# Up projection of a decoder block: a pair's column blocks taken step by step through the seven products, operand sums on GpSimd, mix in five blocks

## The chip, the core and the metric

The kernel runs on one core of a Trainium2 chip. The metric is the device time of one execution in microseconds (us), lower is better. Engine names in the profile: PE is TensorE (matmul), PEld its weight load, DVE is VectorE, ACT is ScalarE, POOL is GpSimd, SP is SyncE, which issues the DMA transfers.

## What is computed

The reference is a whole decoder block on 2048 tokens and 1024 channels: an RWKV-7 branch and an S5 branch, merged by gates, then a gated MLP with a causal convolution. The change touches the merge and the first half of the MLP:

```python
y_b = z[..., :D_MODEL] * jax.nn.sigmoid(z[..., D_MODEL:])           # z = y_s5 @ w_glu
mix = (gates[..., :D_MODEL] * y_a + gates[..., D_MODEL:] * y_b) @ w_out   # y_a = y_rwkv @ w_branch
h = h + rms_norm(mix, norm_mix_post)
hn = rms_norm(h, norm_ffn_pre)
up = hn @ ffn_w_up                                  # 2048 x 1024 by 1024 x 5632
a = causal_dwconv(up[..., :D_FF], conv_w, conv_b)   # 3 taps over the tokens, D_FF = 2816
f = (gelu(a) * up[..., D_FF:]) @ ffn_w_down
h = h + rms_norm(f, norm_ffn_post)
```

All is float32. A product in full precision is made of three passes of TensorE: each operand is split into a high part (a rounded copy, type fp32r) and a low part (the rest), and high by high, low by high and high by low are added up in PSUM.

## The kernel before

The stages run one after the other. Four matter here: `branch_mix` ("mix", 1562 to 1850 us of the profiled execution), `token_projection` as "mixout" (the product with w_out and the two norms, 1850 to 2086), `ffn_up` ("up", 2086 to 3016) and `token_projection` again as "down" (to the end).

**The up stage** makes the product by Strassen's scheme in Winograd's form: seven products of quarters instead of eight. The quarters of x are A11, A21 (first half of the channels; first and second 512 tokens) and A12, A22 (second half of the channels). From them come S1 = A21 + A22, S2 = S1 - A11, S3 = A11 - A21 and S4 = A12 - S2. Of the weights of a pair of output tiles come T1, T2, the difference that takes B12's place, and T4 in the same way (`sums`, L2583 to L2588, four operations of VectorE). The seven products are P_1 (A11), P_2 (A12), P_6 (S2), P_5 (S1), P_7 (S3), P_3 (S4) and P_4 (A22), in this order. A product is 12 matmuls: four high by high (L2453), four low by high (L2456), four high by low (L2459).

The 2048 tokens are two phases of 1024, FIRST and SECOND. In each phase a loop goes over 11 pairs of FF tiles (`pair`). A pair has two parts: part 0 is `a`, which goes through the convolution and the GELU, part 1 is `b`, the factor behind it. Each part has its weights split for itself (`high` L2488 on ScalarE, `low` L2592 on VectorE, seven slots). TensorE goes unit by unit; a unit is a block of columns that passes through all seven products before the next begins. FIRST has three units (`a` columns 0 to 255, `a` 256 to 513, `b` 0 to 511; the two columns past 512 are the tokens before the phase's first, which the convolution needs), SECOND has two (`a` 512 columns, `b` 512). A unit uses three PSUM banks qa, qb, qc. Between products, ScalarE copies the running sums out of qa and qc (`copied` L2479: p1, u2, p5, u3) and TensorE waits for these copies before it adds on in the same bank: P_6 waits for p1, P_7 for u2, P_3 for p5, P_4 for u3. VectorE adds them up into `up_a_pre` (L2657, L2664, L2667), makes the three taps of the convolution for each of the two halves of tokens (L2686 and the two lines behind it) and, after the GELU on ScalarE (L2512), the four products of 512 columns with `b` (to L2722).

The parts of x are made where a phase begins: `x_sum` (L2604 to L2617) and `x_low` (L2624) on VectorE, `x_high` (L2508) on ScalarE, each for 4 x 512 (FIRST 4 x 514) columns, in the order written out. In the last pair of FIRST, SyncE issues sixteen loads of the second 1024 tokens' x (`load_rest` L2400) after the last P_1 and P_2, and the operands of SECOND are made then and between the pairs. SyncE also loads the weights of a pair by parts (`load_set` L2394, two loads of 1 MB) and stores a pair's `hidden` (L2426, one store of 1 MB).

**Mixout** loads x's first quarters and the first weight set for the up stage among its own loads (L2141, L2143); its matmuls have L2177.

**The mix stage** goes over eight output tiles; for each, six blocks of 344 columns (`N_BLOCKS`) of the a product, then six of the two GLU products (L1870), with two PSUM banks for the former and six for the latter. ScalarE makes the sigmoid (L1923), VectorE the products into `term` and `mixed` (L1939 to L1953).

Of the kernel before, what the change touches and what calls it, by code (L numbers as in the profile page):

```python
# [59 lines left out]
UP_ROW = 528  # L60
# [1708 lines left out]
def branch_mix(nc, name, sems, psum, ya_hi, ya_lo, a_first, yb_dram, w_tiles, gates, mix_out, weight, gate, raw_own, weight_loaded, gate_a_loaded, act_loaded):  # L1769
# [9 lines left out]
    with ExitStack() as ctx:  # L1779
# [5 lines left out]
        sig = sb("sig", [P, SLOTS, N_TOK], F32)  # L1785
        term = sb("term", [P, SLOTS, N_TOK], F32)
# [4 lines left out]
        HALF = N_BLOCKS // 2  # L1791
# [10 lines left out]
        A_BANKS, GLU_BANKS = 2, 6  # L1802
# [3 lines left out]
        def a_bank(n):  # L1806
            return GLU_BANKS + n % A_BANKS

        def glu_bank(n, j):
            return (2 * n + j) % GLU_BANKS  # L1810

        @block.sync
        def _(sp):
# [9 lines left out]
            def load_gate_a(m):  # L1823
                sp.wait_ge(a_mixed, m * N_BLOCKS + N_BLOCKS)
                sp.dma_start(gate[:, 0, :], gates[bass.ds(m, 1)].rearrange("o p t -> p (o t)")).then_inc(gate_a_loaded, 16)

            def load_gate_b(m, h):
                cols = slice(h * (T // 2), (h + 1) * (T // 2))
                sp.wait_ge(mixed_ready, m * N_BLOCKS + (h + 1) * HALF)
# [6 lines left out]
            def store(m, u):  # L1836
                sp.wait_ge(mixed_ready, m * N_BLOCKS + 2 * N_BLOCKS)
                sp.dma_start(mix_out[bass.ds(m, 1)].rearrange("o p t -> p (o t)"), mixed[:, u, :]).then_inc(stored[u], 16)
# [24 lines left out]
        def _(pe):  # L1863
            pe.sem_inc(a_done, SLOTS * N_BLOCKS)
            pe.sem_inc(glu_done, 2 * SLOTS * N_BLOCKS)
# [7 lines left out]
            def tile(m, i, u):  # L1873
                pe.wait_ge(split_hi, PIECES * m + 1)
                pe.wait_ge(split_lo, PIECES * m + 1)
                for n in range(N_BLOCKS):
                    pe.wait_ge(a_mixed, m * N_BLOCKS + n + N_BLOCKS - A_BANKS + 1)
                    cols = slice(a_first + n * N_TOK, a_first + (n + 1) * N_TOK)
                    product(psum[:, a_bank(n), 0:N_TOK], u, 0,
                            lambda k: ((w_hi, ya_hi[:, k, cols]), (w_hi, ya_lo[:, k, cols]), (w_lo, ya_hi[:, k, cols]))).then_inc(a_done, 1)  # L1880
                for n in range(N_BLOCKS):
                    cols = slice(n * N_TOK, (n + 1) * N_TOK)
                    pe.wait_ge(act_split_lo, (n + 1) * K4)
                    pe.wait_ge(split_hi, PIECES * m + PIECES)
                    pe.wait_ge(split_lo, PIECES * m + PIECES)
                    for j in range(2):
                        if j == 0:
                            pe.wait_ge(sig_ready, m * N_BLOCKS + n + 1)
                        else:
                            pe.wait_ge(za_used, m * N_BLOCKS + n + 1)  # L1890
                        product(psum[:, glu_bank(n, j), 0:N_TOK], u, 2 - j,
# [4 lines left out]
        def _(act):  # L1896
            act.sem_inc(sig_ready, 3)

            def split(m, u):
# [3 lines left out]
                act.wait_ge(glu_done, (m + 1) * 2 * N_BLOCKS)  # L1903
# [9 lines left out]
            def tile(m, i, u):  # L1913
# [4 lines left out]
                for n in range(N_BLOCKS):  # L1918
                    if isinstance(m, int) and m == 0 and n + 3 < N_BLOCKS:
                        split_activations(n + 3)  # L1920
                    act.wait_ge(glu_done, ((m + SLOTS) * N_BLOCKS + n) * 2 + 1)
                    act.wait_ge(za_used, m * N_BLOCKS + n + 2)
                    nc.scalar.activation(sig[:, n % 2, :], psum[:, glu_bank(n, 0), 0:N_TOK], ACT.Sigmoid).then_inc(sig_ready, 1)  # L1923
# [5 lines left out]
        def _(dve):  # L1929
            dve.sem_inc(za_used, 3)  # L1930
            dve.sem_inc(a_mixed, N_BLOCKS)
            dve.sem_inc(mixed_ready, N_BLOCKS)
# [14 lines left out]
            def tile(m, i, u):  # L1947
                dve.wait_ge(stored[u], 16 * i + 16)
                dve.wait_ge(gate_a_loaded, 16 * m + 16)
                for n in range(N_BLOCKS):  # L1950
                    cols = slice(n * N_TOK, (n + 1) * N_TOK)
                    dve.wait_ge(a_done, (m + SLOTS) * N_BLOCKS + n + 1)
                    nc.vector.tensor_tensor(mixed[:, u, cols], psum[:, a_bank(n), 0:N_TOK], gate[:, 0, cols], ALU.mult).then_inc(a_mixed, 1)  # L1953
# [3 lines left out]
                for n in range(N_BLOCKS):  # L1957
                    cols = slice(n * N_TOK, (n + 1) * N_TOK)
                    q = m * N_BLOCKS + n
                    if isinstance(m, int) and m == 0 and n + 3 < N_BLOCKS:  # L1960
                        split_activations(n + 3)
                    dve.wait_ge(gate_b_loaded[n // HALF], 16 * m + 16)
                    dve.wait_ge(glu_done, ((m + SLOTS) * N_BLOCKS + n) * 2 + 2)
                    dve.wait_ge(sig_ready, q + 1 + 3)
                    nc.vector.tensor_tensor(term[:, n % 2, :], psum[:, glu_bank(n, 1), 0:N_TOK], sig[:, n % 2, :], ALU.mult).then_inc(za_used, 1)
# [931 lines left out]
```

## Time and profile before

| | us |
|---|---|
| time, median of 3 runs | 3517.49 (3510.97 to 3517.65) |
| the profiled execution, its own time | 3515.69 |
| its span | 3513.9 |
| PE busy | 3208.3 (91%), mean granted clock 0.957 |
| PEld busy | 2850.7 (81%) |
| DVE busy | 1823.9 (52%) |
| ACT busy | 1204.1 (34%) |
| POOL busy | 121.3 (3%) |
| mix, 288 us | PE 275.1, DVE 130.9, ACT 52.5 |
| mixout, 236 us | PE 205.0, DVE 108.0, ACT 74.7 |
| up, 930 us | PE 872.0, DVE 644.9, ACT 393.1 |
| down, 498 us | PE 481.1, DVE 139.4, ACT 105.5 |

Busy times are those of the one profiled execution; an idle engine that nobody waits for costs nothing. The clock is the share of TensorE's full speed (2.4 GHz) that was granted, averaged over a stretch.

### The profile page before, as it was taken

How to read it: one execution, taken by the hardware profiler on the slowest of the kernel's cores; microseconds unless marked ns; L12 is line 12 of the kernel's file. 1: busy time of each engine (PE TensorE's matmuls, PEld its weight loads, DVE VectorE, ACT ScalarE, POOL GpSimd, SP SyncE). 2: the span in 40 equal slices, each digit the busy share in tenths (PEclk: the TensorE clock that was granted, in tenths of full speed). 3: DMA queues.
4: the chain of work that ended last, by engine and by line, in shares of the span. 5: the costliest groups of instructions: out<-in, count | busy, mean ns of one | idle time of the engine just before them, and what ended most of it. 6: DMA issues, size and time to landing. Idle time of an engine off the chain costs nothing. (4 is left out here: it accounts for less than half of the span.)

```text
span 3513.9 us, 70199 instructions
## 1 busy us (share of the span) xinstructions
PE 3208.3 (91%) x26794; PEld 2850.7 (81%) x26794; DVE 1823.9 (52%) x3270; ACT 1204.1 (34%) x1987; POOL 121.3 (3%) x126
## 2 busy tenths in 40 slices
PE   6999999999775888869998878999979999999998
PEld 6999999999754777759996757888858888788887
DVE  6566642222285566645434456766776776401433
ACT  5211123334373444442113334444443333311311
POOL 0000000000000222220000000000000000000000
PEclk8999999999887999979999989999989999999999
DMA  5233334333474334334326731221231222411432
GB/s 158 91 112 115 128 123 134 124 123 116 161 276 141 82 90 98 87 105 143 110 80 205 213 104 60 83 84 72 86 106 72 84 72 98 141 49 49 145 116 89
DMA packets 322659, 397.56 MB, mean 113 GB/s; under 512 B 134368, under 2 KB 263264, under 8 KB 311056
## 3 DMA queue, kind: packets, MB, share of 16 engines
q1 hardware_dynamic: 322576, 396.44, 35.7%
q8 instruction: 53, 0.87, 0.1%
q14 instruction: 30, 0.25, 0.0%
HBM read 252.97 MB, written 143.39 MB: 113 GB/s over the span
## 5 line engine op out<-in xcount | busy, mean ns | idle before, releaser
L434 PE MATMUL psum<-x_hi,proj_w_hi 128*128 128x344 f32 x1632 | 534.3, 327 | 4.4 <-DVE proj_w_lo L521 4.4
L434 PE MATMUL psum<-x_lo,proj_w_hi 128*128 128x344 f32 x1632 | 524.5, 321 | 0.0
L434 PE MATMUL psum<-x_hi,proj_w_lo 128*128 128x344 f32 x1632 | 523.3, 321 | 0.0
L2453 PE MATMUL psum<-up_x,up_w_hi 128*128 128x512 f32 (+2 forms) x1540 | 353.6, 352 | 57.4 <-ACT up_p L2479 50.5
L2459 PE MATMUL psum<-up_x,up_w_hi 128*128 128x512 f32 (+2 forms) x1540 | 352.1, 351 | 3.0 <-DVE up_x L2624 3.0
L2456 PE MATMUL psum<-up_x,up_w_lo 128*128 128x512 f32 (+2 forms) x1540 | 351.8, 351 | 0.0
L2453 PEld LDWEIGHTS psum<-up_x,up_w_hi 128*128 128x128 f32 x1540 | 259.5, 190 | 100.3 <-issue 52.7
L434 PEld LDWEIGHTS psum<-x_hi,proj_w_hi 128*128 128x128 f32 x1632 | 309.3, 190 | 5.8 <-issue 4.4
L434 PEld LDWEIGHTS psum<-x_lo,proj_w_hi 128*128 128x128 f32 x1632 | 309.0, 189 | 1.3
L434 PEld LDWEIGHTS psum<-x_hi,proj_w_lo 128*128 128x128 f32 x1632 | 308.7, 189 | 0.0
L2459 PEld LDWEIGHTS psum<-up_x,up_w_hi 128*128 128x128 f32 x1540 | 259.0, 189 | 44.2 <-DVE up_x L2624 3.5
L2456 PEld LDWEIGHTS psum<-up_x,up_w_lo 128*128 128x128 f32 x1540 | 259.2, 190 | 40.7
L2177 PE MATMUL psum<-down_w_hi,down_a_hi 128*128 128x512 f32 x704 | 274.9, 391 | 8.8 <-DVE down_w_lo L2321 7.2
L2177 PE MATMUL psum<-down_w_lo,down_a_hi 128*128 128x512 f32 x704 | 274.4, 390 | 0.0
L2177 PE MATMUL psum<-down_w_hi,down_a_lo 128*128 128x512 f32 x704 | 274.4, 390 | 0.0
L2177 PEld LDWEIGHTS psum<-down_w_hi,down_a_hi 128*128 128x128 f32 x704 | 132.5, 188 | 37.7 <-issue 7.6
L2177 PEld LDWEIGHTS psum<-down_w_lo,down_a_hi 128*128 128x128 f32 x704 | 132.6, 188 | 27.5
L2177 PEld LDWEIGHTS psum<-down_w_hi,down_a_lo 128*128 128x128 f32 x704 | 132.4, 188 | 27.5
L2271 DVE TENSOR_TENSOR down_a_lo<-down_a_raw,down_a_hi 128x1408 fp32r<-128x1408 f32 x32 | 51.9, 1622 | 196.4 <-ACT down_a_hi L2209 192.6
L2488 ACT ACTIVATE up_w_hi<-up_weight 128x512 fp32r<-128x512 f32 x176 | 110.2, 628 | 111.6 <-PE psum L2459 111.6
L2592 DVE TENSOR_TENSOR up_w_lo<-up_t_sums,up_w_hi 128x512 fp32r<-128x512 f32 x132 | 89.1, 688 | 93.1 <-ACT up_w_hi L2488 93.1
L498 ACT ACTIVATE proj_mixed<-psum 128x344 f32<-128x344 f32 x96 | 43.9, 457 | 268.6 <-PE psum L434 268.5
(341 smaller groups left out, 5703.1 us busy)
## 6 DMA issues: line engine op xcount, KB each, us to landing
up_weight<-in_w_up_sets SPq DMA_DIRECT2D x44, 1024.0 KB, 5.0
scratch_hidden<-up_hidden SPq DMA_DIRECT2D x22, 1024.0 KB, 4.7
down_a_raw<-scratch_hidden SPq DMA_DIRECT2D x32, 704.0 KB, 6.2
proj_area<-scratch_s_tab SPq DMA_DIRECT2D x32, 608.5 KB, 3.8
scratch_s_tab<-proj_area SPq DMA_DIRECT2D x16, 1089.0 KB, 4.3
proj_weight<-in_w_in_tiles SPq DMA_DIRECT2D x34, 512.0 KB, 4.1
scratch_gates<-proj_mixed SPq DMA_DIRECT2D x16, 1032.0 KB, 4.0
chunk_pre<-scratch_roles SPq DMA_DIRECT2D x128, 128.0 KB, 2.7
```

The source lines that it names most:

```text
L434: mm = nc.tensor.matmul(psum[:, bank(v, n), 0:N_TOK], w[:, v, k, :], x[:, k, cols], start=(k == 0 and w is w_hi and x is x_hi), stop=(k == ...
L498: nc.scalar.activation(mixed[:, v, n * N_TOK:(n + 1) * N_TOK], done, ACT.Sigmoid).then_inc(evacuated, 1)
L2177: mm = nc.tensor.matmul(psum[0:n, 2 * u + h, :], a[:, u, k, 0:n], w[:, k, h * HALF:(h + 1) * HALF], start=(k == 0 and a is a_hi and w is w ...
L2271: nc.vector.tensor_tensor(a_lo[:, u, :, 0:n], (a_raw if n == P else a_meta)[:, :, 0:n], a_hi[:, u, :, 0:n].bitcast(F32), ALU.subtract).the ...
L2453: nc.tensor.matmul(out, w_hi[:, j, k, :], x_hi(phase, j)[:, k, cols], start=opens and k == 0, stop=False, skip_group_check=True)
L2456: nc.tensor.matmul(out, w_lo[:, j, k, :], x_hi(phase, j)[:, k, cols], start=False, stop=False, skip_group_check=True)
L2459: mm = nc.tensor.matmul(out, w_hi[:, j, k, :], x_lo(phase, j)[:, k, cols], start=False, stop=closes and k == K4 - 1, skip_group_check=True)
L2488: nc.scalar.activation(w_hi[:, j], weight_of(part, j), ACT.Copy).then_inc(w_hi_ready, 1)
L2592: V.tensor_tensor(w_lo[:, j], weight_of(part, j), w_hi[:, j].bitcast(F32), ALU.subtract).then_inc(w_lo_ready, 1)
```

## The change

In `ffn_up` the order of loops is turned: a pair goes through seven steps (P_1, P_2, P_6, P_7, P_4, P_5, P_3), and in each step all units of the pair, of both parts, pass through that product. A turn is called q = 2 x step + part, 0 to 13; the weights have seven slots for both parts together (q % 7), and `high` and `low` on ScalarE and VectorE run seven turns ahead. Each unit has two PSUM banks: `a_bank` for P_1, P_6, P_7 and P_4, copied out by ScalarE after each, and `c_bank` for P_2, and for P_5 and P_3. There is no copy of P_5: VectorE adds it and P_3 straight from the bank to what has been copied (`added`), and P_3 waits for `c22_done`. VectorE's other work has fixed places among the turns: the taps of half 0 at q=9 and of half 1 at q=12, the weight sums of the next pair at q=9, 10 and 11, the product with `b` of half 0 at q=11 and of half 1 at q=1 of the next pair, 1024 columns each.

The sums S1 to S4 are made on GpSimd. High and low parts of x go, product by product, to buffers that a product before has released (`HI_AT`, `LO_AT`, `RAW_AT`), spread over the turns of the first pair of FIRST, the last of FIRST and the first of SECOND. The two extra columns stand ahead of the 512 and no longer behind them, and a row has 516 columns in place of 528. Weights are loaded in halves (m1, m2) for both parts, four loads of 512 KB for a pair; each half of `hidden` is stored by itself. Mixout loads both parts of the first weight set. The mix stage has five blocks (416, 416, 416, 408, 408) in place of six of 344, four GLU banks in place of six, and `sig` does the work of `term`.

```diff
-UP_ROW = 528
+UP_ROW = 516
...
-        sig = sb("sig", [P, SLOTS, N_TOK], F32)
-        term = sb("term", [P, SLOTS, N_TOK], F32)
+        sig = sb("sig", [P, SLOTS, 416], F32)
...
+        WIDTHS = (416, 416, 416, 408, 408)
...
-        A_BANKS, GLU_BANKS = 2, 6
+        A_BANKS, GLU_BANKS = 2, 4
...
-                    act.wait_ge(za_used, m * N_BLOCKS + n + 2)
+                    act.wait_ge(mixed_ready, m * NB + n + NB - 1)
...
+            for half in range(2):
+                sp.sem_inc(stored[half], 16)
+
+            def pair(phase, m, first, last):
...
+                if not final:
+                    sp.wait_ge(w_lo_ready, 14 * g + 4)
+                    sp.wait_ge(t_ready, 8 * g + 8)
+                    load_m(0, after, m1_loaded)
...
+                if last and phase == FIRST:
+                    sp.wait_ge(product_done[P_1], units_before(SECOND, 0))
+                    load_rest(A11)
+                    load_rest(A21)
...
+            def pair(phase, m, first, last):
+                g, u0, n = pair_of(phase, m), units_before(phase, m), n_units(phase)
+                for step in range(7):
+                    for v, part, c0, c1 in units(phase):
...
+                        freed, count = ((c21_done, u + 1 - n + 3), (c12_done, u + 1 - n + 3), (p1_copied, u + 1), (u2_copied, u + 1),
+                                        (u3_copied, u + 1), (c11_done, u + 1), (c22_done, u + 1))[step]
...
+                        pe.wait_ge(freed, count)
+                        pe.wait_ge(w_hi_ready, 14 * g + q + 1)
+                        pe.wait_ge(x_hi_ready[step], phase + 1)
...
+            for op in (O_S1, O_S2, O_S3, O_S4):
+                x_sum(FIRST, op)
+            for op in (O_S3, O_S1, O_S2, O_S4):
+                x_sum(SECOND, op)
...
+            low(0, 0)
+            x_low(FIRST, O_A11)
+            low(0, 1)
+            low(0, 2)
+            sums_12(0, 0)
+            x_low(FIRST, O_A12)
+            low(0, 3)
+            sums_12(0, 1)
+            low(0, 4)
+            low(0, 5)
+            x_low(FIRST, O_S2)
+            sums_34(0, 0)
+            sums_34(0, 1)
+            low(0, 6)
...
+                    if step == P_2:
+                        added(phase, m, step, part, first_half, 0, p1_copied, c11_done)
+                    if step == P_5:
+                        added(phase, m, step, part, second_half, 1, u3_copied, c22_done)
+                    if step == P_3:
+                        added(phase, m, step, part, first_half, 1, u2_copied, c12_done)
+                    if not (final and q >= 7):
+                        low(g if q < 7 else g + 1, (q + 7) % 14)
+                    if q == 1 and not (first and phase == FIRST):
+                        gated(g - 1, 1, u0)
+                    if q == 9:
+                        conv(phase, m, 0)
+                        if not final:
+                            sums_12(g + 1, 0)
+                    if q == 10 and not final:
+                        sums_12(g + 1, 1)
+                    if q == 11:
+                        gated(g, 0, u0 + n_units(phase))
+                        if not final:
+                            sums_34(g + 1, 0)
+                            sums_34(g + 1, 1)
+                    if q == 12:
+                        conv(phase, m, 1)
+                    if first and phase == FIRST:
+                        for at, op in ((4, O_S3), (6, O_A22), (7, O_S1), (8, O_S4)):
+                            if q == at:
+                                x_low(FIRST, op)
+                    if last and phase == FIRST and q == 13:
+                        x_low(SECOND, O_A11)
+                    if first and phase == SECOND:
+                        for at, op in ((1, O_A12), (3, O_S2), (5, O_S3), (6, O_A22), (7, O_S1), (8, O_S4)):
+                            if q == at:
+                                x_low(SECOND, op)
```

## Rows read from the trace of the kernel before

**Rows 1.** Windows: stretch (us), busy by engine, clock, DMA share, GB/s.

```profile
2008.00:2014.00 6.00, 0.00 (x0) 0.00 (x0) 1.12 (x1) 2.18 (x4) 0.00 (x0) 0.50 0.95 343
2086.00:3016.00 930.00, 871.97 (x4620) 746.77 (x4620) 644.94 (x935) 393.10 (x639) 0.00 (x0) 0.97 0.22 78
2592.00:2594.00 2.00, 2.00 (x6) 1.59 (x5) 2.00 (x5) 0.00 (x0) 0.00 (x0) 0.50 0.00 0
2600.00:2700.00 100.00, 100.00 (x434) 81.08 (x433) 70.56 (x101) 40.07 (x66) 0.00 (x0) 1.00 0.21 74
```

**Rows 2.** Timeline, TensorE, units of the first phase: start, us, instruction [wait].

```profile
2158.29 0.64 PE L2453 MATMUL psum<-up_x,up_w_hi 128*128 128x256 f32 x4
...
2202.18 0.71 PE L2453 MATMUL psum<-up_x,up_w_hi 128*128 128x256 f32 x4 [0.61 <-ACT up_p L2479]
...
2209.31 0.65 PE L2453 MATMUL psum<-up_x,up_w_hi 128*128 128x258 f32 x4
...
2219.40 1.09 PE L2453 MATMUL psum<-up_x,up_w_hi 128*128 128x512 f32 x4
...
2238.86 0.64 PE L2453 MATMUL psum<-up_x,up_w_hi 128*128 128x256 f32 x4
```

**Rows 3.** Timeline, ScalarE, the table load ahead of the copy of P_1.

```profile
2240.54 1.28 ACT L2479 ACT_TABLE_LOAD   x1 [0.79 <-PE psum L2459]
```

**Rows 4.** Timeline, TensorE, the two long waits of the up stage.

```profile
2120.00 1.19 PE L2453 MATMUL psum<-up_x,up_w_hi 128*128 128x256 f32 x4 [21.75 <-ACT up_p L2479]
...
2589.24 2.05 PE L2453 MATMUL psum<-up_x,up_w_hi 128*128 128x512 f32 x4 [23.22 <-ACT up_p L2479]
```

**Rows 5.** Timeline, all engines, from a product's end to the low part.

```profile
2983.75 1.09 PE L2453 MATMUL psum<-up_x,up_w_hi 128*128 128x512 f32 x4
...
2984.45 0.62 ACT L2488 ACTIVATE up_w_hi<-up_t_sums 128x512 fp32r<-128x512 f32 x1
...
2985.10 0.69 DVE L2592 TENSOR_TENSOR up_w_lo<-up_t_sums,up_w_hi 128x512 fp32r<-128x512 f32 x1 [2.04 <-ACT up_w_hi L2488]
```

**Rows 6.** Timeline, VectorE, low part, edge copy, taps of two halves, weight sums.

```profile
2220.53 0.69 DVE L2592 TENSOR_TENSOR up_w_lo<-up_t_sums,up_w_hi 128x512 fp32r<-128x512 f32 x1 [0.85 <-ACT up_w_hi L2488]
2221.14 0.16 DVE L2679 COPY up_edge<-up_a_pre 128x4 f32 x1
2221.50 0.81 DVE L2686 TENSOR_SCALAR up_hidden<-up_a_pre,cols_sb 128x1024 f32<-128x1024 f32 x1 [0.20 <-DVE up_edge L2679]
...
2225.09 0.81 DVE L2686 TENSOR_SCALAR up_hidden<-up_a_pre,cols_sb 128x1024 f32<-128x1024 f32 x1
...
2228.68 0.68 DVE L2583 TENSOR_TENSOR up_t_sums<-up_weight 128x512 f32<-128x512 f32 x1
...
2230.01 0.69 DVE L2586 TENSOR_TENSOR up_weight<-up_weight 128x512 f32<-128x512 f32 x1
```

**Rows 7.** Tile views of up_a_pre and up_x: count, ns shortest/median/longest, stretch; forms.

```profile
L2664 DVE TENSOR_TENSOR up_a_pre<-psum,up_u x33: 415/425/692, 2127.5 to 2992.3; 128x256 f32<-128x256 f32 x22, 128x512 f32<-128x512 f32 x11
...
L2624 DVE TENSOR_TENSOR up_x<-up_x_raw,up_x x14: 2284/2294/2302, 2089.7 to 2588.5; 128x2056 fp32r<-128x2056 f32 x7, 128x2048 fp32r<-128x2048 f32 x7
```

**Rows 8.** Timeline of GpSimd and VectorE together, and VectorE's line L1519 as a whole.

```profile
1297.33 1.27 POOL L1750 TENSOR_TENSOR chunk_flat<-chunk_flat,chunk_post 128x512 f32<-128x512 f32 x1 [9.64 <-ACT chunk_flat L1648]
1298.03 0.86 DVE L1519 TENSOR_TENSOR chunk_m<-chunk_m,chunk_decay 128x256 f32<-128x256 f32 x1
...
L1519 DVE TENSOR_TENSOR chunk_m<-chunk_m,chunk_decay x32: 424/426/935, 1137.0 to 1540.1; 128x256 f32<-128x256 f32 x32
```

**Rows 9.** Timeline, VectorE, the last product of the up stage.

```profile
3014.54 0.69 DVE L2722 TENSOR_TENSOR up_hidden<-up_hidden,psum 128x512 f32<-128x512 f32 x1 [0.29 <-PE psum L2459]
```

**Rows 10.** Timeline, TensorE, a wait in mixout and one in the mix stage.

```profile
2014.16 0.80 PE L2177 MATMUL psum<-mixout_w_hi,mixout_a_hi 128*128 128x512 f32 x1 [9.93 <-DVE mixout_a_lo L2271]
...
1582.11 0.43 PE L1870 MATMUL psum<-rwkv_y_hi,mix_w_hi 128*128 128x344 f32 x1 [2.79 <-DVE mix_mixed L1953]
```

**Rows 11.** DMA issues, 2000 to 2060: times, KB each, us from issue to landing.

```profile
up_weight<-in_w_up_sets SPq DMA_DIRECT2D x1, 1024.0 KB, 7.7
```

More of the change, by code:

```diff
@@ L2350, in ffn_up @@
         block = ctx.enter_context(nc.Block())
         FF_PAIRS, LAST = M_FF // 2, M_FF // 2 - 1
-        EDGE = CONV_W - 1
         FIRST, SECOND = range(2)
         REST = 16 * (UP_COLS // P)
-        A11, A21, A22, A12 = range(4)
-        RAW_AT = {FIRST: 0, SECOND: 4}
-        PLACE = {FIRST: (2, 3, 5, 4, 0, 1, 6), SECOND: (5, 4, 1, 0, 2, 3, 6)}
-        OP_A11, OP_A12, OP_S2, OP_S1, OP_S3, OP_S4, OP_A22 = range(7)
-        P_1, P_2, P_6, P_5, P_7, P_3, P_4 = range(7)
-        x_hi = lambda phase, op: x_space[2 * PLACE[phase][op]]
@@ new lines, in ffn_up @@
+        A11, A21, A12, A22 = range(4)
+        O_A11, O_A12, O_S2, O_S3, O_A22, O_S1, O_S4 = range(7)
+        P_1, P_2, P_6, P_7, P_4, P_5, P_3 = range(7)
+        RAW_AT = {FIRST: (12, 10, 13, 9), SECOND: (0, 1, 2, 3)}
+        HI_AT = {FIRST: (0, 2, 4, 6, 8, 10, 13), SECOND: (1, 8, 9, 10, 11, 12, 13)}
+        LO_AT = {FIRST: (1, 3, 5, 7, 9, 11, 12), SECOND: (0, 2, 5, 6, 3, 4, 7)}
+        QUARTER = {O_A11: A11, O_A12: A12, O_A22: A22}
+        x_hi = lambda phase, op: x_space[HI_AT[phase][op]]
@@ L2490, in x_high @@
             def x_high(phase, op):
-                n = width_of(phase)
-                last_units = units_before(SECOND, 0)
                 if phase == SECOND:
-                    quarter = {OP_A11: A11, OP_A12: A12, OP_A22: A22}.get(op)
-                    if quarter is not None:
-                        act.wait_ge(rest_loaded[quarter], REST)
-                    held = {OP_A11: P_6, OP_A12: P_5, OP_S2: P_3, OP_S1: P_7, OP_A22: P_4}.get(op)
+                    if op in QUARTER:
+                        act.wait_ge(rest_loaded[QUARTER[op]], REST)
@@ new lines, in x_high, with copies @@
+                nc.scalar.activation(x_hi(phase, op)[:, :, used(phase)], source_of(phase, op)[:, :, used(phase)], ACT.Copy).then_inc(x_hi_ready[op], 1)
+            def copies(phase, m, step, part, into, free, copied):
+                for v, _, c0, c1 in of_part(phase, part):
+                    act.wait_ge(product_done[step], units_before(phase, m) + v + 1)
+                    act.wait_ge(*free)
+                    late = into is second_half
+                    s0 = max(c0, EDGE) if late else c0
+                    half = {P_1: 0, P_6: 1, P_7: 1, P_4: 0}[step]
+                    nc.scalar.activation(into(part, half, s0, c1), psum[:, a_bank(v), s0 - c0:c1 - c0], ACT.Copy).then_inc(copied, 1)
@@ L2573, in _ @@
             V = nc.vector
[L2574 to L2582 removed]
+            for half in range(2):
+                dve.sem_inc(b_used[half], 1)
+                dve.sem_inc(conv_done[half], 1)
@@ new lines, in added @@
+            def added(phase, m, step, part, into, half, copied, done):
+                for v, _, c0, c1 in of_part(phase, part):
+                    u = units_before(phase, m) + v
+                    s0 = max(c0, EDGE) if into is second_half else c0
+                    dve.wait_ge(product_done[step], u + 1)
+                    dve.wait_ge(copied, u + 1)
+                    dst = into(part, half, s0, c1)
+                    V.tensor_tensor(dst, psum[:, c_bank(v), s0 - c0:c1 - c0], dst, ALU.add).then_inc(done, 1)
```

642 lines of the change are left out of this document (283 added, 359 removed).

## The prediction

> **What bounds the kernel now.** First the busy times by stage. The up stage is 930 us long, TensorE works in 872 of them, and from 2600 to 2700 it has not one gap, with the full clock granted [rows 1]. So in this stage time follows TensorE: only what makes it wait, or makes a matmul longer, counts. Then TensorE's timeline. A pair of the first phase lasts (2238.86 - 2158.29)/2 = 40.29 us. Its work is 84 matmuls of 256 columns (117.5 ns apart), 84 of 258 (10.09 us, 120.1 ns) and 84 of 512 (19.46 us, 231.7 ns), 39.42 us in all; the other 0.87 hangs on the wait of 0.61 for the copy of P_1 [rows 2], which ScalarE makes only after a table load of 1.28 [rows 3]. A pair of the second phase is 168 x 0.2317 = 38.93 and waits for nothing. Two long waits are left: 21.75 us in the first pair and 23.22 where the phases meet, both behind the chain of operands on VectorE [rows 4]. With the slow clock behind them and the small waits that is about 60 us, the most that the edit of the up stage could return.
>
> **Up stage, steady pairs.** The number of matmuls and columns does not change (units of 258, 256 and 512). The copy of P_1 now has the other units between itself and its reader, so the 0.87 goes. What is late next: P_3 adds to the bank of P_5, so it waits until VectorE has read P_5 out of it (c22_done). TensorE reaches P_3 of a unit one step after it began P_5: 5.63 us (5.56 in the second phase). VectorE comes to that add only behind the turn q=9, in program order. Counted from the moment when P_4 ends and P_5 begins: 1.35 us to the low part of w (copy, high part, low part [rows 5]); 0.61 for that low part, 0.36 from the edge copy to the first tap, 3.59 for the three taps of one half, 1.33 for two sums of weights [rows 6]. That is 7.24. Then the add itself, 0.42 for 256 columns [rows 7] or 0.69 for 512, and 0.06 to wake TensorE: 7.7 and 8.0. It waits 7.7 - 5.63 = 2.1 us in a pair of the first phase, 8.0 - 5.56 = 2.4 in one of the second. VectorE then is some 8 us late at the pair's end, and catches up by P_2 or P_6 of the next, where only two or three low parts and an add are asked of it; so nothing adds up. Queued behind it are ScalarE's GELU and, one pair later, nothing that TensorE needs sooner. Nine middle pairs of the first phase: 9 x (2.1 - 0.87) = +11. Nine of the second: 9 x 2.4 = +22. The last pair has no weight sums and does its taps before P_5 begins: 0.
> The other queues have room. VectorE has 14 low parts, 8 weight sums, 9 adds, 6 taps and 2 products of 1024 columns in a pair, about 29 us of 41. ScalarE loses the copy of P_5 and the table loads. SyncE issues four loads of 512 KB and two stores of 512 KB for two loads and one store of 1 MB; the later weights are asked for at 22 us of a pair (after the low part of q=6), and 5 us later they are there, before VectorE wants them at 33.
>
> **GpSimd and VectorE.** A sum of 128x2056 on GpSimd is not in the trace; 128x512 took 1.27 us, so four times that is 5.1, and 4.7 if 0.1 of it is fixed. I take 4.8, the four sums of a phase 19.2. More telling: an operation of VectorE with both inputs in SBUF that takes 0.42 us took 0.86 when it began under a GpSimd sum. It began at 1298.03, the sum ended at 1298.60, and it ended 0.29 after that [rows 8]: as if it had stood still until the sum was over. I take it so: each GpSimd sum stops low parts, weight sums and taps for its whole time, but not adds from PSUM.
> The Trainium skill (SBUF — State Buffer, the section "Who interferes with whom") states this as a rule, an exclusive lock of a shared port pair, and the trace agrees. Its page GPSIMD Engine Reference (Elementwise) gives 4497 ns for 2048 elements; by it the four sums would take 1 us less.
>
> **First pair.** VectorE has to do, until the weights of P_7 are split, seven low parts (4.2), eight weight sums (5.1) and three low parts of x (3 x 2.3 [rows 7]) = 16.2, GpSimd 19.2, and x_low of S2 must wait for the last sum. One after the other they end at 0.2 + 35.4 = 35.6 after the stage's start. Four low parts, three adds and x_low of S3 follow: P_7 can go past its high parts at 42. P_4, P_5, P_3 and the rest of P_7 are 4.7 + 16.9, VectorE's two extra x_lows make the P_3 wait 3.4 and P_4's 0.6: the pair ends at 67 to 68 us after 2086.6. Now it ends at 2158.29, that is 71.7 [rows 2]. Term: -3.5. Without any blocking VectorE is bound only by S4 at 19.5, P_7 goes on at 31 and the pair ends at 56: -15.5.
>
> **Where the phases meet.** Clock zero is the start of the last pair. Sixteen loads are issued after P_1 and P_2 and land by 26. The first GpSimd sum begins at 22.8, when P_7 releases its buffer. The four come between the low parts of q=7 to 9 and the taps, so the adds of P_5 come at about 49 in place of 35.5: P_3 waits 16 and ends at 57; the clock falls in such a wait, and after the one of 23.22 it was still at half, 1.2 GHz, from 2592 to 2594, three to five us after the matmuls began again [rows 1, 4], so 1.8 of it is lost clock. x_low of A11 stands behind all of that turn: 64.7 in place of 58.9, 5.8 of waiting and 1.5 of clock. In the next pair A12, S2 and S3 are made just before their product, each behind a low part that waits for the product before: 3.5 + 1.95 + 2.4. With the P_3 wait of 2.7 the first pair of the second phase ends at 114. TensorE's last product ends where VectorE's last begins, at 3014.5 [rows 9], so now these two pairs take 3014.5 - 10 x 38.93 - (2158.29 + 9 x 40.29) = 104. Term: +10. Without blocking: 101, -3.
>
> **The rest.** The second weight set (1.05 MB) is loaded in the stage before, ahead of the activations for which TensorE already waits 9.93 us [rows 10] behind 16 loads and the first set (7.7 us to landing [rows 11]); at the 343 GB/s moved there [rows 1] it costs 3.1: +3 (0 if it slips beside, 7.7 if it is served alone). At the end, taps, GELU and gating of the second half now follow the last product: VectorE's last product begins at 3014.54 and takes 0.69 [rows 9], so TensorE's end to the last store is 0.8; it becomes 0.7 + 0.4 + 3.4 of taps less the 2.8 of the last unit, 1.05, 1.2, and the store: about 4.4. +3.5. Mix: 1440 matmuls of 416 or 408 columns for 1728 of 344, at 3.3 + 0.446 x columns ns (from 256 and 512 [rows 2]) -1 us in all; the a blocks of the first tile no longer wait 2.79 for the fourth bank [rows 10], but two later blocks wait some 1.5 for activations; -2. The term is -3, between -5 and +1. x now lies at a shifted offset: 2 columns before each 512, rows of 516 in place of 528. The trace has only a hint: 258 columns take 1.7 ns more than the line through 256 and 512 says. On 4620 matmuls this would be 8 us; bounds 0 and 16 (twice, for both ends). I take +4, since 258 has it already in a third of the first phase's.
>
> Sum: -3.5 + 11 + 10 + 22 + 3 + 3.5 - 3 + 4 = +47. The profiled execution took 3515.7, 1.8 below the median of 3517.5: 3515.7 + 47 = 3563.
>
> **Rivals.** (1) GpSimd does not hold VectorE up. For it: the colliding rows are short operations only. Against: they all end alike after the sum. Start -12, meeting -13: 3538. (2) The offset of x costs both ends of each row in full: +12, 3575. For it the 258 columns, against it that 344-column rows starting in the middle of a line show nothing. (3) Ends faster: making the operands bit by bit hides both chains wholly. That is -28 at the start (21.75, the smaller waits before it and the clock) and -25 at the meeting in place of -3.5 and +10: 3563 - 60 = 3503. It decides only if the two return over 40 of these 53 us, since all other terms come to +40. Against it: x_low of S2 needs all four sums, and x_low of A11 follows the taps in program order. (4) The edit does not do what it costs me: the adds of P_5 come in time. That needs the chain of 7.24 to be under 5.2. Then 2.1 x 11 + 2.4 x 10 = 47 go: 3516, no change.
>
> **Numbers.** Forecast 0.56, (1) 0.2, (2) 0.12, (3) 0.07, (4) 0.05. Time 3563. The range 3530 to 3585 takes in (1) and (2) and the bounds of sums, load and offset; (3) and (4) are left out. A measurement of this kernel tells about 0.2% (7 us) from nothing. Faster 0.08, same 0.05, slower 0.87.
>
> **What would show it.** Right: TensorE idle about 2 us before the first matmul of P_3 in each pair, released by VectorE's add of P_5; pairs of 41.5 and 41.3 us; no table load in the loops; low parts of some 5 us while GpSimd adds; a wait of over 10 us in the last pair of the first phase. Wrong: P_3 without a wait, then (3) or (4); VectorE's low parts at 0.69 under GpSimd, then (1); 512 columns at over 233.5 ns, then (2).

## The result

The changed kernel takes 3584.97 us (median of 4 runs, 3584.74 to 3587.16), the one before 3516.86 (4 runs, 3510.97 to 3517.65): ratio 1.0199, 95% interval 1.0181 to 1.0216. That is 68 us slower. Forecast was slower by 46, at 3563; the time is at the very end of the range (3530 to 3585), and the loss is half as large again as the one forecast. The range was laid around a kernel before of 3517.49, so its end allowed a loss of 67.5 us; measured against the runs of the kernel before beside it, the loss is 68.1.

The profiled execution has a span of 3582.9 us, 69.0 more than before. By the starts of TensorE's matmuls it divides like this (a pair is counted from its first matmul of P_1 to that of the next pair):

| stretch | before | after | difference | forecast |
|---|---|---|---|---|
| first matmul of mix to first of mixout | 294.3 | 289.5 | -4.8 | -3 |
| to the first of the up stage | 229.0 | 231.2 | +2.2 | +3 |
| first pair | 69.2 | 65.3 | -3.9 | -3.5 |
| nine pairs, first phase | 362.6 | 388.8 | +26.2 | +11 |
| the two pairs where the phases meet | 104.3 | 116.7 | +12.4 | +10 |
| nine pairs, second phase | 350.3 | 385.2 | +34.9 | +22 |
| the last pair | 39.1 | 39.4 | +0.3 | 0 |
| its end to the first of down | 7.2 | 10.6 | +3.4 | +3.5 |
| all else | | | -1.7 | 0 |

The +4 forecast for the offset of x lies inside the pairs and is taken up below. All rows but two stand within 3 us of the forecast; the two of the steady pairs are 28 us above it. The page of the changed kernel puts the stalls of the up stage in its group list (engine, line, operation, shape and count, busy us and mean ns, idle time before it and its releaser):

```profile
L2485 PE MATMUL psum<-up_x,up_w_hi 128*128 128x512 f32 (+2 forms) x1540 | 364.8, 360 | 66.7 <-DVE up_a_pre L2666 37.3
L2491 PE MATMUL psum<-up_x,up_w_hi 128*128 128x512 f32 (+2 forms) x1540 | 364.3, 360 | 23.5 <-DVE up_x L2656 23.5
L2648 DVE TENSOR_TENSOR up_w_lo<-up_weight,up_w_hi 128x512 fp32r<-128x512 f32 x176 | 142.2, 819 | 222.7 <-ACT up_w_hi L2506 222.6
```

Two things are to be seen beside the waits: a matmul takes 360 ns on the mean where it took 352, with the same columns, and a low part of weights 819 ns where 0.69 us is its own time [rows 5]. The first means that TensorE was slower and not only idle.

**A steady pair.** Timeline of the second pair of the first phase, VectorE and TensorE, from the low part of q=9 to the end of P_3's wait:

```profile
2180.83 0.69 DVE L2648 TENSOR_TENSOR up_w_lo<-up_weight,up_w_hi 128x512 fp32r<-128x512 f32 x1 [2.32 <-ACT up_w_hi L2506]
...
2181.92 0.81 DVE L2686 TENSOR_SCALAR up_hidden<-up_a_pre,cols_sb 128x1024 f32<-128x1024 f32 x1 [0.31 <-DVE up_edge L2680]
...
2184.34 1.28 DVE L2690 SCALAR_TENSOR_TENSOR up_hidden<-up_a_pre,cols_sb,up_hidden 128x1024 f32<-128x1024 f32 x1 [0.16 <-DVE up_hidden L2688]
...
2186.26 0.69 DVE L2636 TENSOR_TENSOR up_t_sums<-up_weight,up_t_sums 128x512 f32<-128x512 f32 x1
2186.87 0.75 DVE L2666 TENSOR_TENSOR up_a_pre<-psum,up_a_pre 128x256 f32<-128x256 f32 x2
2187.53 0.72 PE L2485 MATMUL psum<-up_x,up_w_hi 128*128 128x258 f32 x4 [2.17 <-DVE up_a_pre L2666]
...
2194.79 0.40 PE L2485 MATMUL psum<-up_x,up_w_hi 128*128 128x258 f32 x2
```

This is the chain of the forecast, link by link: low part, taps, two weight sums, and only then the add of P_5 for which TensorE stands still. The wait is 2.13 to 2.17 us here (2.1 forecast) and 2.49 to 2.52 in the second phase (2.4 forecast). There the profile names ScalarE as the releaser (timelines of VectorE, ScalarE and TensorE):

```profile
2691.90 0.68 DVE L2666 TENSOR_TENSOR up_a_pre<-psum,up_a_pre 128x512 f32<-128x512 f32 x1
2692.02 0.63 ACT L2506 ACTIVATE up_w_hi<-up_t_sums 128x512 fp32r<-128x512 f32 x1 [0.27 <-DVE up_t_sums L2636]
2692.83 1.18 PE L2485 MATMUL psum<-up_x,up_w_hi 128*128 128x512 f32 x4 [2.52 <-ACT up_w_hi L2506]
```

The two end 0.07 us apart. The high part is one of the next pair (turn q=4, made at q=11), while P_3 needs the one of its own turn q=12, made at q=5; so what TensorE waits for is the add of P_5, as in the first phase.

But in the pair of the first phase shown above P_3 needs 7.26 us from its start to the next pair, where the 36 matmuls of a step take 5.69 elsewhere. Windows of 6 us behind the wait, in this pair and the next (stretch; busy us and instructions of PE, PEld, DVE, ACT, POOL; clock; DMA share; GB/s), and 2 us in a pair of the second phase:

```profile
2188.00:2194.00 6.00, 6.00 (x32) 5.62 (x31) 5.96 (x10) 0.63 (x1) 0.00 (x0) 0.72 0.18 75
2232.00:2238.00 6.00, 6.00 (x41) 5.48 (x40) 5.96 (x10) 1.27 (x2) 0.00 (x0) 1.00 0.22 87
...
2694.00:2696.00 2.00, 2.00 (x7) 1.51 (x6) 2.00 (x4) 0.00 (x0) 0.00 (x0) 0.50 0.00 0
```

In the first of them the granted clock is 0.72 on the mean and TensorE gets 32 matmul records through, in the second it is 1.00 and gets 41. The third, in the second phase, shows that the fall is to half, 1.2 GHz. Such a fall stands behind the waits of 6 of the 9 middle pairs of the first phase (43.7 us long, the others 42.2) and 5 of 9 of the second (43.5 and 41.9).

**GpSimd and VectorE.** Timeline of both at the start of the up stage:

```profile
2087.87 4.86 POOL L2602 TENSOR_TENSOR up_x_raw<-up_x_raw,up_x_first 128x2056 f32<-128x2056 f32 x1
2088.27 6.63 DVE L2656 TENSOR_TENSOR up_x<-up_x_first,up_x 128x2056 fp32r<-128x2056 f32 x1
2092.70 6.71 POOL L2604 TENSOR_TENSOR up_x_raw<-up_x_first 128x2056 f32<-128x2056 f32 x1
2094.82 10.12 DVE L2648 TENSOR_TENSOR up_w_lo<-up_weight,up_w_hi 128x512 fp32r<-128x512 f32 x2
```

and VectorE where the phases meet, with TensorE's wait:

```profile
2563.92 14.20 DVE L2648 TENSOR_TENSOR up_w_lo<-up_weight,up_w_hi 128x512 fp32r<-128x512 f32 x3 [2.31 <-ACT up_w_hi L2506]
2578.05 4.46 DVE L2680 COPY up_edge<-up_a_pre 128x2 f32<-128x2 f32 x1
...
2587.72 1.23 PE L2485 MATMUL psum<-up_x,up_w_hi 128*128 128x258 f32 x4 [13.58 <-DVE up_a_pre L2666]
```

The low part of x, 2.29 us of work, began 0.4 after a GpSimd sum and lasted 6.63: it ended 2.17 after the sum. Three low parts of weights took 14.20 us under the second phase's sums, and TensorE waited 13.6 us for the adds of P_5 (16 forecast). Even the edge copy of 2 columns, with one input, lasted 4.46 us under the last of these sums, where [rows 6] has 0.16 for one of 4 columns.

### The profile page after: what moved, and what is told of

The parts are those of the page before. It is cut to its first block and busy times, and to the rows that moved or that the text cites. A ratio compares the mean times of both kernels' runs of the same rounds, so it can differ in the third digit from the quotient of the medians.

```text
span 3582.9 us, 69302 instructions
## 1 busy us (share of the span) xinstructions
PE 3240.6 (90%) x26506; PEld 2868.6 (80%) x26506; DVE 1833.2 (51%) x3186; ACT 1169.4 (33%) x1927; POOL 161.5 (5%) x134
## 5 line engine op out<-in xcount | busy, mean ns | idle before, releaser
L2485 PE MATMUL psum<-up_x,up_w_hi 128*128 128x512 f32 (+2 forms) x1540 | 364.8, 360 | 66.7 <-DVE up_a_pre L2666 37.3
L2491 PE MATMUL psum<-up_x,up_w_hi 128*128 128x512 f32 (+2 forms) x1540 | 364.3, 360 | 23.5 <-DVE up_x L2656 23.5
L2488 PE MATMUL psum<-up_x,up_w_lo 128*128 128x512 f32 (+2 forms) x1540 | 363.2, 359 | 3.8 <-DVE up_w_lo L2648 3.8
L2485 PEld LDWEIGHTS psum<-up_x,up_w_hi 128*128 128x128 f32 x1540 | 265.9, 196 | 116.6 <-issue 30.0
L2491 PEld LDWEIGHTS psum<-up_x,up_w_hi 128*128 128x128 f32 x1540 | 268.6, 197 | 68.3 <-DVE up_x L2656 26.1
L2488 PEld LDWEIGHTS psum<-up_x,up_w_lo 128*128 128x128 f32 x1540 | 268.2, 196 | 47.5 <-DVE up_w_lo L2648 4.6
L2182 PE MATMUL psum<-down_w_hi,down_a_hi 128*128 128x512 f32 x704 | 275.1, 391 | 10.6 <-DVE down_w_lo L2326 10.6
L2648 DVE TENSOR_TENSOR up_w_lo<-up_weight,up_w_hi 128x512 fp32r<-128x512 f32 x176 | 142.2, 819 | 222.7 <-ACT up_w_hi L2506 222.6
L2506 ACT ACTIVATE up_w_hi<-up_t_sums 128x512 fp32r<-128x512 f32 x132 | 82.8, 628 | 183.5 <-PE psum L2491 134.6
```

The lines of the kernel that those rows point to most:

```text
L2182: mm = nc.tensor.matmul(psum[0:n, 2 * u + h, :], a[:, u, k, 0:n], w[:, k, h * HALF:(h + 1) * HALF], start=(k == 0 and a is a_hi and w is w ...
L2485: nc.tensor.matmul(out, w_hi[:, q % 7, k, :], x_hi(phase, step)[:, k, c0:c1], start=opens and k == 0, stop=False, skip_group_check=True)
L2488: nc.tensor.matmul(out, w_lo[:, q % 7, k, :], x_hi(phase, step)[:, k, c0:c1], start=False, stop=False, skip_group_check=True)
L2491: mm = nc.tensor.matmul(out, w_hi[:, q % 7, k, :], x_lo(phase, step)[:, k, c0:c1], start=False, stop=closes and k == K4 - 1, skip_group_ch ...
L2506: nc.scalar.activation(w_hi[:, q % 7], weight_of(part, step), ACT.Copy).then_inc(w_hi_ready, 1)
L2648: V.tensor_tensor(w_lo[:, q % 7], weight_of(part, step), w_hi[:, q % 7].bitcast(F32), ALU.subtract).then_inc(w_lo_ready, 1)
```

## The experiments

**Is TensorE slower because it stood still?** `e1_fill` is the changed kernel with the wait kept and filled. The extra matmuls write to a PSUM bank that nobody reads.

```diff
+                        if step == P_3 and v == 0:
+                            pe.wait_ge(w_hi_ready, 14 * g + q + 1)
+                            pe.wait_ge(x_hi_ready[step], phase + 1)
+                            for n_fill in range(16 if phase == FIRST else 10):
+                                nc.tensor.matmul(psum[:, 7, 0:c1 - c0], w_hi[:, q % 7, 0, :], x_hi(phase, step)[:, 0, c0:c1], start=True, stop=True, skip_group_check=True)
                         pe.wait_ge(freed, count)
```

> The changed kernel with 16 (first phase) or 10 (second phase) extra matmuls in every pair, issued just before TensorE's wait for the adds of P_5, into a PSUM bank that nobody reads; they take 1.9 and 2.3 us of a wait of 2.14 and 2.49, so the wait stays and TensorE is busy in it. Theory A: in 12 of 19 pairs the clock is at half for some 3 us behind that wait because TensorE stood still in it; then no half clock is left, all middle pairs take 42.2 (first phase) and 41.95 (second), 11 to 12 times 1.5 us go, the last pair gains 2.3, and the time is 3585 - 18 + 2 = 3569. Theory B: the clock falls in this stage for another reason than the wait; pairs of 43.7 and 43.5 stay and the time is 3585 to 3590.

Measured: 3570.18 us (one run). Timeline of TensorE in the same pair, and windows of this pair and the next:

```profile
2185.87 2.10 PE L2485 MATMUL psum<-up_x,up_w_hi 128*128 128x258 f32 x16
2188.02 0.74 PE L2490 MATMUL psum<-up_x,up_w_hi 128*128 128x258 f32 x4
```

```profile
2186.00:2192.00 6.00, 5.95 (x45) 5.53 (x44) 5.93 (x11) 2.33 (x3) 0.00 (x0) 1.00 0.00 0
2228.00:2234.00 6.00, 5.98 (x44) 5.54 (x44) 5.93 (x11) 2.24 (x3) 0.00 (x0) 1.00 0.00 0
```

The add of P_5 comes at the same place in the pair, P_3 begins 0.2 us earlier, the granted clock is 1.00 through all the middle pairs, and they take 42.2 us in the first phase and 41.8 in the second. Theory A stands, B falls: adding 286 matmuls made the kernel 15 us faster.

**Is it the program order on VectorE?** `e2_order`, on the base of the changed kernel, puts the adds of P_5 ahead of the taps and the first weight sums, in all pairs but the last, and on ScalarE the GELU of half 0 two turns later, behind the taps that it needs. Of its edit on VectorE:

```diff
-                    if q == 9:
-                        conv(phase, m, 0)
-                        if not final:
-                            sums_12(g + 1, 0)
-                    if q == 10 and not final:
-                        sums_12(g + 1, 1)
...
+                        if q == 10:
+                            sums_12(g + 1, 0)
+                        if q == 11:
+                            conv(phase, m, 0)
+                            sums_12(g + 1, 1)
+                        if q == 12:
+                            sums_34(g + 1, 0)
+                            sums_34(g + 1, 1)
+                        if q == 13:
+                            gated(g, 0, u0 + n_units(phase))
+                            conv(phase, m, 1)
```

> The changed kernel with another program order on VectorE (and the GELU of half 0 two turns later on ScalarE): in every pair but the last, the taps of half 0 and the first weight sums stand behind the adds of P_5. Theory A (the chain in front of the add of P_5 makes the wait, and the wait the fallen clock): no wait ahead of P_3, pairs of about 39.9 in place of 43.2 on the mean and 39.2 in place of 42.8, 9 x 3.3 + 9 x 3.6 = 62 us less, 3 to 5 more in the first pair and at the meeting of the phases: 3585 - 66 = 3519. Rival C: VectorE or ScalarE is short of time in a pair, so the wait only moves to the weights or to P_2 of the next pair; then less than half of this goes and the time is above 3550.

Measured: 3518.59 (10 runs, 3513.33 to 3522.42), ratio to the kernel before 1.0006, interval 0.9996 to 1.0016. Window over the nine middle pairs of the first phase:

```profile
2151.60:2509.90 358.30, 358.30 (x2269) 324.32 (x2268) 245.67 (x370) 134.08 (x253) 0.00 (x0) 1.00 0.22 79
```

Not one gap in 358 us, and the full clock. A pair takes 39.81 (39.9 expected), one of the second phase 39.2. The order of a few calls on VectorE, with the GELU moved along, was worth 66 of the 68 us; rival C falls.

**Does the shifted offset of x cost?** A pair of `e2_order` still takes 0.39 us more than the work of one before (39.42), and 0.27 in the second phase. Matmuls of 512 columns are 233.4 ns apart for 231.7, those of 256 at 120.7 for 117.6, those of 258 at 120 in both. The first try, on the changed kernel, changed offset and row length together:

```diff
-UP_ROW = 516
+UP_ROW, OFF = 520, 6
...
-        used = lambda phase: slice(0 if phase == FIRST else EDGE, END)
+        used = lambda phase: slice(OFF if phase == FIRST else OFF + EDGE, OFF + END)
```

(and OFF added wherever columns of x are written or read.)

> The changed kernel with x's 512 columns at offset 8 of a row of 520 (the two extra ones at 6 and 7) in place of offset 2 of a row of 516; nothing else. Theory A: the offset costs 2 to 3 ns for each matmul of 512 and of the second 256 columns; the distance falls from 233.8 to 231.7 ns (512) and from 120.8 to 117.5 (256), 0.46 us in a pair of the first phase and 0.27 in one of the second, about 8 us in all: 3577. Rival D: the distance has to do with the change of units after every 12 matmuls, which stays: 233.8 and 120.8 as before, 3585.

Measured: 3583.41 (4 runs), ratio 1.0186 (1.0169 to 1.0203): the same as the changed kernel. 512 columns stay at some 233.5 ns, 256 come to 119.1. For the 512 columns that looked like D. The next one, on the base of `e2_order`, took a multiple of 64 bytes (`UP_ROW, OFF = 528, 14`):

> The kernel of e2_order with rows of 528 columns and the 512 columns of x at offset 16, so that each row of each block begins at a multiple of 64 bytes; in e3_aligned (offset 8, rows of 520) it was 32. Theory A': the distance of matmuls depends on this, as 231.7 and 117.6 ns in the kernel before, with rows of 528 and offset 0, speak for: 231.7 again, 0.4 us less in each pair, 3510. Rival D: it hangs on the change of units after every 12 matmuls: 233.4 and 120, 3518.

Measured: 3507.98 (one run), pairs of 39.43, matmuls of 256 columns at 117.5 ns and of 512 at 231.7 to 232.6. So it is not the change of units. A' still named the rows; `e8_before_row516` changes only their length in the kernel before (`UP_ROW = 528` to `UP_ROW = 516`):

> The kernel before with rows of 516 columns in place of 528 and nothing else: one number. Theory A' (after e3 and e6: where the rows of x's blocks begin, counted in 64 bytes, sets the distance of the matmuls): 512 columns at about 233.4 ns and 256 at 120 in place of 231.7 and 117.6, 0.2 to 0.4 us a pair, 6 us in all: 3524. Rival: the length of the rows costs nothing by itself, only the offset of 2 columns does: 231.7 and 117.6, 3518.

Measured: 3517.83 (10 runs), ratio 0.9999 (0.9989 to 1.0009), 117.4 and 231 ns. A' as I had put it is wrong: at offset 0 the length costs nothing. Two more, on the base of `e2_order`, take length and offset apart (`UP_ROW = 528`, offset still 2; and `UP_ROW, OFF = 532, 14`, offset 16):

> The kernel of e2_order with rows of 528, and the 512 columns of x still at offset 2. e8_before_row516 showed that rows of 516 with the columns at offset 0 cost nothing in the old order of units. Theory H: in e6_row528 it was the offset (a multiple of 16 columns, 64 bytes) that took the cost away; here it stays: 233.4 and 120.6 ns, pairs of 39.8 and 39.2 us, 3518. Rival I: it was the length of the rows; then 231.7 and 117.6 ns, pairs of 39.4 and 38.9, 3509.

> The kernel of e2_order with the 512 columns of x at offset 16 in rows of 532, so that only the first row of a block begins at a multiple of 64 bytes. Theory H (the offset alone decides): 231.7 and 117.6 ns, pairs of 39.4 and 38.9 us, 3509. Rival I (the length of the rows decides, and 528 is the good one in the new order): 233.4 and 120.6 ns, pairs of 39.8 and 39.2, 3518.

Measured: 3519.31 and 3512.30 (one run each). The starts of two units in a row, 12 matmuls of 512 columns each, first of `e9_row528_off2`, then of `e10_row532_off16`:

```profile
2700.11 1.10 PE L2485 MATMUL psum<-up_x,up_w_hi 128*128 128x512 f32 x4
2702.93 1.10 PE L2485 MATMUL psum<-up_x,up_w_hi 128*128 128x512 f32 x4
```

```profile
2700.49 1.09 PE L2485 MATMUL psum<-up_x,up_w_hi 128*128 128x512 f32 x4
2703.27 1.08 PE L2485 MATMUL psum<-up_x,up_w_hi 128*128 128x512 f32 x4
```

2.82 against 2.78 us: over the whole phase 235.0 and 231.5 ns a matmul. At offset 2 the matmuls are slow with either row length (516 and 528), at offset 0 (516, 528) and at offset 16 (528, 532) they are fast; rows of 532 leave 0.16 us a pair in the first phase. So theory H holds for the cost as a whole, but the length is not without effect: at offset 2, rows of 528 made 235.0 ns of the 233.3 of rows of 516, 0.29 us a pair in the second phase. Offset 8 was no better than 2 for 512 columns and took half of the cost from 256.

**Who holds the two ends of a phase up?** `e5_vector_sums`, on the base of `e2_order`, makes S1 to S4 on VectorE. Where the phases meet, and in the pair behind, it also moves low parts of x (x_low of A11 from q=13 to q=12, the others one or two turns earlier); in the first pair it moves none. Of its edit:

```diff
-        @block.gpsimd
-        def _(pool):
...
+            x_sum(FIRST, O_S1)
+            x_sum(FIRST, O_S2)
             sums_12(0, 0)
             x_low(FIRST, O_A12)
             low(0, 3)
+            x_sum(FIRST, O_S3)
+            x_sum(FIRST, O_S4)
...
+                        for at, op in ((8, O_S3), (8, O_S1), (9, O_S2), (12, O_S4)):
+                            if q == at:
+                                x_sum(SECOND, op)
+                        if q == 12:
+                            x_low(SECOND, O_A11)
```

> The kernel of e2_order with the sums S1 to S4 of x made on VectorE (2.3 us each) in place of GpSimd: in the first pair between the first low parts, at the meeting of the phases in the turns q=8, 9 and 12 of the last pair; x_low of A11 moves to q=12 and the other low parts of x in the pair behind come one or two turns earlier. Theory A (a GpSimd sum holds VectorE's work with both inputs in SBUF up for its whole time): VectorE gets back 19 us in each of the two places and gives 9 for the sums; the first pair takes some 52 us in place of 61, the two pairs of the meeting some 92 in place of 114.5, low parts take 0.69 everywhere: 3518.6 - 30 = 3489. Rival F: what holds the first pair up is the number of operations ahead of x_low of S2, and VectorE is the bound with or without GpSimd; then under 10 us go, 3510.

Measured: 3491.64 (4 runs), ratio to the kernel before 0.992 (0.9903 to 0.9936); 27 us less than `e2_order`. Line view of the low parts, changed kernel and then this one (ns, shortest, median, longest):

```profile
L2648 DVE TENSOR_TENSOR up_w_lo<-up_weight,up_w_hi x176: 677/692/5173, 2085.7 to 3062.7; 128x512 fp32r<-128x512 f32 x176
```

```profile
L2617 DVE TENSOR_TENSOR up_w_lo<-up_weight,up_w_hi x176: 679/692/695, 2094.7 to 2975.4; 128x512 fp32r<-128x512 f32 x176
```

No low part is longer than 0.70 us any more. The meeting takes 93.2 us (114.5 in `e2_order`; 92 expected), the first pair 55.4 (61.1; 52 expected). VectorE has four more operations at each of the two places, and both became shorter. In the first pair nothing else was changed: what GpSimd took off VectorE there was less than what it held up. How much of the 21 us at the meeting belongs to the low parts of x that were moved, no run separates. F holds in part, for the first pair: VectorE works there almost without a gap for its first 29 us. Where the phases meet, these are the longest wait of `e2_order` and that of `e5_vector_sums` (timeline, TensorE):

```profile
2573.24 2.07 PE L2491 MATMUL psum<-up_x,up_w_hi 128*128 128x512 f32 x4 [12.79 <-DVE up_x L2656]
...
2557.99 1.22 PE L2491 MATMUL psum<-up_x,up_w_hi 128*128 128x512 f32 x2 [6.66 <-DVE up_x L2647]
```

Both are for x_low of A11. `e2_order` waits 4.8 and 1.1 us besides for the adds of P_5, this kernel 0.8; the changed kernel waited 13.6 for these adds and 5.8 for the low part.

**The loads in mixout.** `e7_late_sets`, on the base of `e2_order`:

```diff
-                for buffer, source, sem in next_loads:
-                    sp.dma_start(buffer, source).then_inc(sem, 16)
                 with sp.Fori(READY, TILES // 2) as i:
                     row_tiles(i, True)
+                for buffer, source, sem in next_loads:
+                    sp.dma_start(buffer, source).then_inc(sem, 16)
```

> The kernel of e2_order with both loads of the up stage's first weights issued behind the last row tiles of mixout in place of ahead of them; the sixteen loads of x stay. Theory A: the wait of TensorE for activations in mixout (12.1 us in the changed kernel, 9.9 in the one before) is a queue of transfers and falls by the 2 MB, 5 to 6 us: 3513. Rival G: it hangs on the sixteen loads of x (they are strided and slow) and stays within 1 us of 12.

Measured: 3513.30 (one run). TensorE's waits in mixout, changed kernel and then this one (us in all, times, longest):

```profile
PE psum L2182 <- DVE mixout_a_lo L2276: 13.5, 2, 12.1
```

```profile
PE psum L2182 <- DVE mixout_a_lo L2276: 7.7, 2, 6.7
```

12.1 in the changed kernel (11.9 in `e2_order`), 6.7 now: the 2 MB of weights stood ahead of the activations and cost 5.2. Rival G falls. One of the two megabytes was there before the change, with a wait of 9.93 [rows 10]. What is left, 6.7, may be the loads of x; no run shows it.

**The mix stage.** `e4_mix_alone` is the kernel before with the new `branch_mix`.

> The kernel before with the new mix stage alone (five blocks, four GLU banks, no term buffer). Theory A: the 4.8 us that lie between the first matmul of mix and the first of mixout in the two traces are this edit's and nothing behind takes them back: 3516.9 - 5 = 3512. Rival E: mixout waits for the same loads anyway and gives it back, 3516 to 3518.

Measured: 3513.86 (10 runs), ratio 0.9989 (0.998 to 0.9999); the first matmuls of mix and of mixout (timeline) are 290.6 us apart, 294.3 before:

```profile
1568.64 0.71 PE L1875 MATMUL psum<-rwkv_y_hi,mix_w_hi 128*128 128x416 f32 x1 [11.12 <-ACT mix_w_hi L1910]
...
1859.29 0.77 PE L2182 MATMUL psum<-mixout_w_hi,mixout_a_hi 128*128 128x512 f32 x1 [14.62 <-DVE mixout_w_lo L2326]
```

The gain is about 3 us, at the edge of what can be told.

**All of it.** `c2_all` is the changed kernel with the order, VectorE's sums, late sets and offset 16.

> The kernel of e5_vector_sums with the two other edits that the runs spoke for: rows of 528 with the 512 columns at offset 16 (e6_row528) and the first weight sets loaded behind the last row tiles of mixout (e7_late_sets). If the three don't touch one another: 3491.6 - 5.4 for the loads - 8 for the distance of matmuls = 3478, against 3517 to 3519 of the kernel before. Rival: what is won at the start of the up stage is lost to late weights, 3484.

Measured: 3477.12 (4 runs, 3475.08 to 3479.08), ratio 0.988 (0.9864 to 0.9897): faster than the kernel before and than the changed one. The up stage, windows view:

```profile
2079.00:2971.00 892.00, 871.67 (x4620) 745.95 (x4620) 643.08 (x888) 343.08 (x585) 0.00 (x0) 0.99 0.24 81
```

892 us, with the busy time of before [rows 1] and 38 us less around it. `c3_start`, on the base of `c2_all`, went for the rest of the first pair, where TensorE waits 6.7 us for a copy of P_1:

```diff
-            for q in (5, 6):
-                high(0, q)
...
-            sums_12(0, 1)
             low(0, 4)
-            low(0, 5)
             x_low(FIRST, O_S2)
+            sums_12(0, 1)
+            low(0, 5)
...
+                        if first and phase == FIRST and q == 0:
+                            high(0, 5)
+                            high(0, 6)
```

> The kernel of c2_all with another order ahead of the first pair: on ScalarE the high parts q=5 and 6 stand behind the copies of P_1, on VectorE x_low of S2 comes ahead of the second weight sums. In e5_vector_sums TensorE waits 6.68 us for the copy of P_1, which stands behind those high parts, which wait for the weight sums. If that order makes the wait, P_6's last four matmuls start some 5 us earlier: the first pair takes 50 in place of 55, c2_all - 5. Rival: VectorE is busy without a gap up to there, so what is asked of it later waits in its place, and c2_all - 1 comes out.

Measured: 3480.82 (4 runs, 3474.9 to 3483.98), spans of 3473.1 and 3473.3 in the two profiled executions. A miss: the first pair takes 55.4 us for 54.9. Timeline of TensorE at the first P_6:

```profile
2096.68 0.74 PE L2488 MATMUL psum<-up_x,up_w_lo 128*128 128x258 f32 x4 [0.39 <-DVE up_w_lo L2618]
2098.89 0.74 PE L2491 MATMUL psum<-up_x,up_w_hi 128*128 128x258 f32 x4 [1.47 <-DVE up_x L2648]
...
2104.62 0.79 PE L2485 MATMUL psum<-up_x,up_w_hi 128*128 128x512 f32 x1 [2.71 <-ACT up_b_pre L2533]
```

The wait of 6.7 for the copy fell apart into these three, with a slow clock between them (0.69 granted on the mean from 2097.0 to 2104.6). This order gains nothing; another was not tried.

## Why the prediction was right and wrong

*Steady pairs: the mechanism right, the price wrong.* The step that failed is "9 x (2.1 - 0.87) = +11" with its twin "9 x 2.4 = +22": it priced a wait at its length. The working of the 26.2 in the first phase: waits 9 x (2.15 - 0.87) = 11.5; half clock 6 x 1.5 = 9.0; 0.24 each time until the matmuls follow at their pace again, 2.2; distance of matmuls 9 x 0.39 = 3.5. Of the 34.9 in the second: waits 9 x 2.49 = 22.4, half clock 5 x 1.56 = 7.8, 2.2 and 9 x 0.27 = 2.4. The waits alone are 33.9 against the 33 forecast. The clock, 16.8, is the largest part of the miss. I counted a lost clock behind waits of 13 to 23 us only and never asked what one of 2 us does; no row of before had a wait of that length in this stage, and where rows are silent both bounds (0 and 1.8, the price of a long one) had to go into the range: 18 x 1.8 would have been 32. That a wait of 0.61 cost 0.87 in the kernel before [rows 2] was in my own sum, and I did not carry its 0.26 over.

*GpSimd and VectorE: right,* and decisive for the sizes at both ends. Rival (1) is out by the 6.63 and 14.20 above and by `e5_vector_sums`. The one GpSimd row in [rows 8] told the whole story. The rule of the Trainium skill (SBUF — State Buffer, the section "Who interferes with whom": an exclusive lock of a shared port pair) holds here in both directions: GpSimd's third sum took 6.71 us where the others of the first phase took 4.55 to 4.86, and VectorE's low part of x ended 2.2 us after that sum had begun.

*First pair* -3.9 for -3.5, *meeting* +12.4 for +10, *tail* +3.4 for +3.5, *mixout* +2.2 for +3: right within 3 us each. At the meeting this is in part luck: its six waits add up to 28.8 us where the forecast had 32.4, and TensorE worked 16.3 us of it at half clock, some 8 lost, where the forecast had 3.3. The two errors, -3.6 and +4.8, nearly took each other back; the second is the same as in the steady pairs. *Mix* -4.8 between the two traces, -3.7 in the trace of `e4_mix_alone` and -3 in its time, for -3.

*The offset:* forecast +4 with bounds 0 and 16, measured 11 x 0.39 + 11 x 0.27 = 7.3. That is between the forecast and rival (2), 12 us above it, whose sign, 512 columns at over 233.5 ns, did not come: 233.4. The hint in the 258 columns [rows 2] misled: those did not change, since their unit begins at column 0; 256 and 512, which begin elsewhere, did.

*Rival (4)*, the adds in time, is out by the wait in each pair. Its price was good: `e2_order`, where they do come in time, takes 3518.6 for its 3516. *Rival (3)* is out by the two ends, -3.9 and +12.4 for its -28 and -25.

Open: why 11 of 18 waits of nearly one length lose the clock and 7 don't (the pattern is regular, two in three, then every other); and what an offset between 2 and 16 columns changes, since the runs have 2, 8 and 16 only.

## What to carry to other kernels

Price a wait of TensorE by the next pair's start and not by its length: 2.15 us cost up to 3.9 here. In a new order of loops, put on each engine first what the next product waits for, and what merely prepares the next round behind it; that was 66 us. Such an edit should be judged only with the order mended: as handed over it read as a loss of 68 us, and with the order, the sums on VectorE, the late loads and the offset it was some 40 us faster than the kernel before (`c2_all`). Do not give an idle GpSimd work with both inputs in SBUF while VectorE has such work near the critical path: 4.8 us of its time stopped VectorE for as long, and VectorE does the same sum in 2.3.

## What the hardware showed that was not expected

- The clock fell to half behind waits of only 2.1 to 2.5 us, and 16 or 10 useless matmuls in such a wait kept it whole (`e1_fill`).
- Matmuls whose moving operand begins 2 columns (8 bytes) into a row: 512 columns at 233.3 to 235.0 ns in place of 231.5 to 231.7, 256 at 120.7 in place of 117.5. With 64 bytes none of it in rows of 528. With 32 bytes 512 columns were at some 233.5 and 256 at 119.1.
- GpSimd and VectorE stop each other: 6.71 for a sum of 4.6, 6.63 for a low part of 2.29, and 4.46 for a copy of 2 columns.
